# Rows of silu(gate) times up turned in 32x32 blocks by VectorE and placed by DMA, and an earlier load of the first gate half

## The diff under test

In all units but the last, VectorE turns the 32x32 blocks of `arow` into `a_block` (`block_a`), SyncE stores them to `a_blocks` in HBM and loads them back at their places into `raw_aT` with four transfers (`turn_a` of SyncE); `a_high` and `a_low` read them from there instead of PSUM, and TensorE's `turn_a` is called for the last unit alone. The load of the first gate half is issued at the beginning of the last chunk, ahead of that chunk's key and value stores.

```diff
--- before.py
+++ after.py
@@ -79,6 +79,7 @@
 
     k_cols = nc.dram_tensor("k_cols", [P, CHUNKS, QUADS, W // QUADS], F32, kind="Internal").ap()
     p_blocks = nc.dram_tensor("p_blocks", [OWN_CHUNKS * HEADS // 2, P, 2 * DENSE], F32, kind="Internal").ap()
+    a_blocks = nc.dram_tensor("a_blocks", [UNITS - 1, P, OWN_CHUNKS * FW], F32, kind="Internal").ap()
     far_rows = nc.dram_tensor("far_rows", [HEADS, OWN_Q, DIL, HD], F32, kind="Internal").ap()
     far_stats = nc.dram_tensor("far_stats", [HEADS, OWN_Q, DIL, 2], F32, kind="Internal").ap()
 
@@ -162,10 +163,15 @@
 
     mT, x_own = row(begin("ret_w"), ("mT", [2, KT, OWN], F32R), ("x_own", [OWN_CHUNKS, DM], F32))
     down_w = sb("down_w", [P, 2, 2, 2, DM], F32R, begin("ret_w"))
-    x1, h2, gain_mix, gain_post, row_sq, h2T, down_raw, silu, arow, aT = row(
+    x1, h2, gain_mix, gain_post, row_sq, h2T, down_raw, silu, arow, aT, a_block, raw_aT = row(
         after("mixrow"), ("x1", [OWN_CHUNKS, DM], F32), ("h2", [OWN_CHUNKS, DM], F32), ("gain_mix", [DM], F32),
         ("gain_post", [DM], F32), ("row_sq", [DM], F32), ("h2T", [2, KT, OWN], F32R), ("down_raw", [2, 2, DM], F32),
-        ("silu", [2, FW], F32), ("arow", [2, OWN_CHUNKS, FW], F32), ("aT", [2, 2, 2, OWN], F32R))
+        ("silu", [2, FW], F32), ("arow", [2, OWN_CHUNKS, FW], F32), ("aT", [2, 2, 2, OWN], F32R),
+        ("a_block", [2, QUADS, FW // P, OWN_CHUNKS, QUAD], F32), ("raw_aT", [2, QUADS, FW // P, OWN_CHUNKS, QUAD], F32))
+
+    flat_aT = lambda j, part: aT[:, j % 2, part].rearrange("p f n -> p (f n)")
+
+    turned_a = lambda j: raw_aT[:, j % 2].rearrange("p q f a c -> p (f a) q c")
 
     ps = nc.alloc_psum_tensor("ps", [P, 8, 512], F32)
     PROJ, X, A = 0, 2, 4
@@ -185,7 +191,7 @@
         kfar_loaded f_done f_max f_exp f_sum f_turned f_copied fv_done f_masked f_out f_stored f_loaded stats_stored stats_loaded rqk_half m_max m_exp
         decay_loaded rs_done rs_used ro_done ret_centred ret_sq ret_var ret_root ret_done
         late_consts mix_turned mT_hi mT_lo y_done y_sq y_mean y_root x1_done x1_sq x1_mean x1_root h2_turned h2_hi h2_lo
-        d_hi d_lo gu_done silu_done act_done a_rows a_hi a_lo down_done o_sq o_gained o_mean o_root out_done stored""".split()
+        d_hi d_lo gu_done silu_done act_done a_blocked a_stored a_loaded a_rows a_hi a_lo down_done o_sq o_gained o_mean o_root out_done stored""".split()
     S = {n: nc.alloc_semaphore(n) for n in sem_names}
     att_done = [nc.alloc_semaphore(f"att_done{a}") for a in range(OWN_CHUNKS)]
     x_loaded = [nc.alloc_semaphore(f"x_loaded{i}") for i in range(2)]
@@ -396,6 +402,8 @@
                 if i == FIRST_FAR - 1:
                     sp.wait_ge(S["k_stored"], 16 * QUADS * (i + 1))
                     sp.dma_start(kT[:, 0], k_cols[:, FAR_CHUNKS]).then_inc(S["kT_loaded"], 16)
+                if i == CHUNKS - 1:
+                    load_raw(2 * P_GATE)
                 if i >= FIRST_FAR:
                     c = chunk(i)
                     if i == CHUNKS - 2:
@@ -423,7 +431,6 @@
 
             sp.wait_ge(S["k_stored"], 16 * QUADS * CHUNKS)
             sp.dma_start(kT_far[:, 0:2], k_cols[:, 0:2]).then_inc(S["kfar_loaded"], 16)
-            load_raw(2 * P_GATE)
             sp.wait_ge(S["v_stored"], 16 * QUADS * FAR_CHUNKS)
             for n in range(3):
                 load_v_far(n)
@@ -468,13 +475,26 @@
                     sp.wait_ge(S["w_lo"], 2 * (P_FFN + 1) + 1 + j)
                 sp.dma_start(down_raw[:, j % 2], D["down"][j]).then_inc(down_loaded[j % 2], 16)
 
+            def turn_a(j):
+
+                sp.wait_ge(S["a_blocked"], 2 * j + 2)
+                sp.dma_start(a_blocks[j], a_block[:, j % 2]).then_inc(S["a_stored"], 16)
+                if j >= 2:
+                    sp.wait_ge(S["a_lo"], j - 1)
+                sp.wait_ge(S["a_stored"], 16 * (j + 1))
+                blocks = a_blocks[j].rearrange("(q c) (b x) -> b c q x", q=QUADS, b=QUADS)
+                for b in range(QUADS):
+                    sp.dma_start(raw_aT[b * QUAD:(b + 1) * QUAD, j % 2].rearrange("p q f a c -> p q (f a c)"), blocks[b]).then_inc(S["a_loaded"], 16)
+
             for j in range(2, UNITS):
                 load_raw(2 * (P_FFN + j))
                 load_raw(2 * (P_FFN + j) + 1)
                 if j == 2:
                     load_down(0)
                 load_down(j - 1)
+                turn_a(j - 2)
             load_down(UNITS - 1)
+            turn_a(UNITS - 2)
             for a in range(OWN_CHUNKS):
                 for half in range(2):
                     n = slice(half * 512, (half + 1) * 512)
@@ -813,8 +833,6 @@
 
             def turn_a(j):
                 pe.wait_ge(S["act_done"], GU_AT[j, 1] + 1)
-                if j >= 1:
-                    pe.wait_ge(S["a_lo"], j)
                 for a in range(OWN_CHUNKS):
                     for f in range(2):
                         last = nc.tensor.transpose(ps[:, 7, (2 * f + a) * P:(2 * f + a + 1) * P], arow[:, j % 2, a, f * P:(f + 1) * P], ident)
@@ -846,7 +864,6 @@
                 own(P_FFN, h2T, "gu_done", 1, GU_BANK(0, 1), half * KT // 2, (half + 1) * KT // 2)
             for j in range(1, UNITS):
                 gate_up(j, 0)
-                turn_a(j - 1)
                 gate_up(j, 1)
                 if j + 1 < UNITS:
                     down(j - 1)
@@ -1175,10 +1192,15 @@
                 nc.scalar.activation(silu[:, o % 2], ps[:, GU_BANK(j, a), 0:FW], ACT.Silu, scale=rstd[:, 2 + a:3 + a]).then_inc(S["silu_done"], 1)
 
             def a_high(j):
-                act.wait_ge(S["a_rows"], j + 1)
                 if j >= 2:
                     act.wait_ge(S["down_done"], 2 * (j - 1))
-                copy(aT[:, j % 2, 0], ps[:, 7].rearrange("p (f n) -> p f n", f=2)).then_inc(S["a_hi"], 1)
+                if j == UNITS - 1:
+                    act.wait_ge(S["a_rows"], 1)
+                    src = ps[:, 7]
+                else:
+                    act.wait_ge(S["a_loaded"], 16 * QUADS * (j + 1))
+                    src = turned_a(j)
+                copy(flat_aT(j, 0), src).then_inc(S["a_hi"], 1)
 
             gated(0, 0)
             gated(0, 1)
@@ -1589,16 +1611,22 @@
             def gated(j, a):
                 o = GU_AT[j, a]
                 dve.wait_ge(S["silu_done"], o + 1)
-                if j >= 2:
-                    dve.wait_ge(S["a_rows"], j - 1)
                 V.scalar_tensor_tensor(arow[:, j % 2, a], ps[:, GU_BANK(j, a), FW:], rstd[:, 2 + a:3 + a], silu[:, o % 2], ALU.mult, ALU.mult).then_inc(S["act_done"], 1)
 
             def a_low(j):
                 dve.wait_ge(S["a_hi"], j + 1)
-                V.tensor_tensor(aT[:, j % 2, 1], ps[:, 7].rearrange("p (f n) -> p f n", f=2), aT[:, j % 2, 0].bitcast(F32), ALU.subtract).then_inc(S["a_lo"], 1)
+                V.tensor_tensor(flat_aT(j, 1), ps[:, 7] if j == UNITS - 1 else turned_a(j), flat_aT(j, 0).bitcast(F32), ALU.subtract).then_inc(S["a_lo"], 1)
+
+            def block_a(j, a):
+                dve.wait_ge(S["act_done"], GU_AT[j, a] + 1)
+                if j >= 2:
+                    dve.wait_ge(S["a_stored"], 16 * (j - 1))
+                V.transpose(a_block[:, j % 2, :, :, a], arow[:, j % 2, a].rearrange("p (f b c) -> p b f c", b=QUADS, c=QUAD)).then_inc(S["a_blocked"], 1)
 
             gated(0, 0)
             gated(0, 1)
+            block_a(0, 0)
+            block_a(0, 1)
             split(2 * (P_FFN + 2))
             split_down(0)
             for j in range(1, UNITS):
@@ -1609,7 +1637,11 @@
                 if j + 1 < UNITS:
                     split(2 * (P_FFN + j + 1) + 1)
                 split_down(j)
+                if j + 1 < UNITS:
+                    block_a(j, 0)
                 gated(j, 1)
+                if j + 1 < UNITS:
+                    block_a(j, 1)
             a_low(UNITS - 1)
             dve.wait_ge(S["post_in"], 16)
             for a in range(OWN_CHUNKS):
```

## The computation

```python
h   = rms_norm(x, g_pre_mix)
rq, rk, rv, rg, aq, ak, av = split(h @ w_in)
mix = concat(groupnorm(retention(rq, rk, rv)) * silu(rg), dilated_attention(aq, ak, av)) @ w_out
x   = x + rms_norm(mix, g_post_mix)
h   = rms_norm(x, g_pre_ffn)
f   = (silu(h @ w_gate) * (h @ w_up)) @ w_down        # w_gate, w_up: 1024 x 2816
x   = x + rms_norm(f, g_post_ffn)
```

## The kernel as it stood

| what | value |
|---|---|
| time, median of 3 | 592.65 us |
| the profiled execution: time, span of the slowest core | 589.51 us, 587.6 us |
| spans of the cores | 579.6 to 587.6 us |
| busy: TensorE, VectorE, ScalarE | 574.1 us (98%), 331.3 us (56%), 262.7 us (45%) |
| feed-forward stage, 450 to 500 us: TensorE, VectorE, ScalarE | 50.00, 27.12, 24.26 us of 50 |
| waits of TensorE for another engine over 0.5 us | 4.8 us (VectorE, `ret_w`), 1.2 us (VectorE, `qz`) |
| SyncE issues the load of the first gate half | at 297.03 us; it lands 11.35 us after the issue |
| last key chunk: turned by VectorE, stored by DMA | 286.67 us, 297.02 us |
| VectorE ends the first half of the `P_RQK` panel, which frees the buffer | 289.29 us |

### Its profile

The page is one execution under the profiler, slowest core; times in us unless marked ns, Lnnn a source line. Parts: engine busy times, 40 slices in busy tenths (PEclk is TensorE's granted clock), DMA queues, the critical chain, the costliest instruction groups (busy, mean ns, idle before and its releaser), DMA issues.

```text
span 587.6 us, 8517 instructions; the slowest of 8 cores (579.6 to 587.6 us)
## 1 busy us (share of the span) xinstructions
PE 574.1 (98%) x3336; PEld 476.4 (81%) x3336; DVE 331.3 (56%) x637; ACT 262.7 (45%) x419; POOL 18.6 (3%) x30
## 2 busy tenths in 40 slices
PE   9999999999999999999996999999999999999996
PEld 7878888888888887888885888788888888888884
DVE  5885445543565346532659546868864454566424
ACT  5787323433334233422545523466755444455322
POOL 0010000000000000000000002100000000000000
PEclk9999999999999999999999899999999999999998
DMA  8965445343334333425979425594754455554001
GB/s 235 336 195 126 122 103 154 124 128 107 108 108 127 89 109 108 125 55 156 327 215 261 135 57 156 139 362 162 265 203 175 156 210 215 214 210 194 27 0 73
DMA packets 39384, 93.60 MB, mean 159 GB/s; under 512 B 9008, under 2 KB 22576, under 8 KB 33456
## 3 DMA queue, kind: packets, MB, share of 16 engines
q1 hardware_dynamic: 36944, 92.87, 49.4%
q10 hardware_dynamic: 2400, 0.18, 0.3%
HBM read 82.53 MB, written 10.50 MB: 158 GB/s over the span
## 4 chain that ended last, share of the span: by engine, by line
PE 85%; DVE 6%; DMA 5%; SPq 2%; issue 1%; ACT 1%; DVEq 0%; POOLq 0%; POOL 0%
PE ps L493 71%; PE ps L528 6%; DMA raw_k<-in_k_tiles 2%; DMA raw<-in_gate_halves 2%; PE ps L571 2%; DMA k_cols<-k_out 1%; PE ps L500 1%; DVE ring L1304 1%; SPq L351 1%; PE ps L709 1%; PE ps L549 1%; PE ps L820 1%; PE ps L726 1%; PE ps L694 0%; DVE ring L1231 0%
## 5 line engine op out<-in xcount | busy, mean ns | idle before, releaser
L493 PE MATMUL ps<-ring,hT 128*128 128x512 f32 x672 | 159.9, 393 | 0.0
L493 PEld LDWEIGHTS ps<-ring,hT 128*128 128x128 f32 x672 | 124.1, 188 | 27.4 <-issue 2.1
L493 PE MATMUL ps<-ring,h2T 128*128 128x512 f32 x528 | 124.7, 392 | 0.3 <-DVE h2T L1562 0.3
L493 PEld LDWEIGHTS ps<-ring,h2T 128*128 128x128 f32 x528 | 98.2, 188 | 20.5 <-DVE h2T L1562 0.5
L493 PE MATMUL ps<-ring,hT_own 128*128 128x512 f32 x288 | 71.3, 401 | 0.5 <-DVE ring L1304 0.3
L864 ACT ACTIVATE ring<-raw,firsts 128x512 fp32r<-128x512 f32 x104 | 67.0, 714 | 8.9 <-DMA raw<-in_gate_halves 6.5
L1231 DVE SCALAR_TENSOR_TENSOR ring<-raw,firsts,ring 128x512 fp32r<-128x512 f32 x96 | 65.6, 746 | 6.7 <-ACT ring L864 6.5
L493 PEld LDWEIGHTS ps<-ring,hT_own 128*128 128x128 f32 x288 | 53.8, 191 | 12.6 <-issue 1.6
L493 PE MATMUL ps<-down_w,aT 128*128 128x512 f32 x264 | 62.0, 390 | 0.0
L493 PEld LDWEIGHTS ps<-down_w,aT 128*128 128x128 f32 x264 | 49.4, 188 | 10.6 <-DVE aT L1598 0.5
L1175 ACT ACTIVATE silu<-ps,rstd 128x256 f32<-128x256 f32 x22 | 10.4, 474 | 84.7 <-PE ps L493 81.7
(11 more groups left out here) (188 smaller groups left out, 591.6 us busy)
## 6 DMA issues: line engine op xcount, KB each, us to landing
raw<-in_ffn_halves SPq DMA_DIRECT2D x20, 1024.0 KB, 5.2
down_raw<-in_down SPq DMA_DIRECT2D x11, 1024.0 KB, 7.2
xin<-in_x SPq DMA_DIRECT2D x16, 512.0 KB, 4.1
xT<-in_xT SPq DMA_DIRECT2D x14, 512.0 KB, 4.7
k_cols<-k_out SPq DMA_DIRECT2D x64, 64.0 KB, 1.8
raw<-in_out_halves SPq DMA_DIRECT2D x4, 1024.0 KB, 5.1
v_rows<-v_out SPq DMA_DIRECT2D x40, 64.0 KB, 2.2
v_far<-v_rows SPq DMA_DIRECT2D x8, 320.0 KB, 8.9
```

What stands on the lines that cost most here:

```text
L493: last = nc.tensor.matmul(dst, stationary(s, k), moving(m, k), start=start and k == ks[0] and n == 0, stop=stop and k == ks[-1] and n == 2)
```

## On the chip

New time over old: 1.0076, so slower.

The changed kernel takes 597.03 us (median of 4 runs, 596.48 to 599.16) against 592.76 us of the kernel before on the same chip: 1.0076 times, 95% interval 1.0056 to 1.0096. Run again on another chip it took 1.0111 times (1.0090 to 1.0132), 596.63 against 590.18 us. The profiled execution has spans of 589.5 to 594.7 us; core 5 is the slowest there, core 2 was before. A few runs, in which the cores of one die were granted a lower clock, are left out of every ratio.

What follows compares the result with a forecast made beforehand. The prediction took TensorE to bound the feed-forward stage. Its terms, -3.6 us for transposes, +2 for stalls and -3 for the earlier load, summed to -4.6, so 588.0 us, range 582.5 to 596.0.

Steps and rivals of the forecast that it cites:

- ten sets of transposes less save 3.6 us: Feed-forward units: four transposes hold TensorE 0.36 us per unit; ten units lose them, 3.6 us saved on the critical path.
- The new loop: Feed-forward units: 8.4 us of ScalarE and VectorE plus 8 us round trip, 16.4 us against TensorE's about 16.4 us.
- 2 us of stall in all: Feed-forward units: 1.5 us of stall charged in unit 0, which has no down product between, and 0.5 for the rest.
- The trip as a fixed number: Feed-forward units: round trip put at about 6.5 us undisturbed, about 8 behind each unit's two 1 MB weight loads.
- What a stall costs was taken as its length: Feed-forward units: stalls entered the sum as 1.5 us in unit 0 and 0.5 us for the rest.
- The earlier load saves 4.8 us: First gate half: loading at about 289.5 instead of 297.4 should mostly remove TensorE's 4.83 us wait for VectorE.
- less 2 us for the key stores and the far keys' load: Earlier gate load: last key stores and far keys' load queue behind 1 MB, charged 2 us; 3 us gain remain.
- The way to the other side: Feed-forward units: trip of 9.5 us, every unit waits 1.5 us, 15 us against 6.6 saved, 601 us; chance of slower 0.22.

## Review

### Why the prediction was wrong

The prediction was 588.0 us (582.5 to 596.0), faster; measured were 597.03 us against 592.76, slower by 4.3 us. The main cause: the round trip of the turned rows passes the weight loads. In each unit its store of 256 KB lands only when about 2 MB of weights issued ahead of it have drained, 5.5 us instead of 2.1, so the loop from one copy of the turned rows to the next (weight splits and block turns, store, loads) takes 17.2 to 18.5 us, longer than the 16.3 us that TensorE needs for a unit, and TensorE waits in most units (8 of 10 on core 2, 11.8 us). With the wait for the trip taken away, and all its transfers kept, the kernel took 579.3 us (0.9807 of before); with half of those weights (the down weights from unit 2 on) not loaded, 585.69 us beside 596.63 us for the changed kernel on the same chip, with a store of 2.1 us.

Step by step:

- *TensorE is the bound of the units, and ten sets of transposes less save 3.6 us.* Right, and a little small: with the wait for the trip taken away a unit takes 16.32 us against 16.80, which is 4.8 us in ten units; the 0.36 us read from one unit should have been 0.48.
- *The new loop is 8.4 us of ScalarE and VectorE plus a trip of 8 us, just even with TensorE; 2 us of stall in all.* This is the step that failed: the trip was sized too small. The 8.4 us were met (8.4). The trip took 8.7 to 10.1 us, 5.2 to 6.6 of them the store; its price of 2.1 us came from a place with 0.5 MB issued ahead of it, and the 2 MB of weights were charged 1.5 us for the whole trip. In a loop that is even with the bound every tenth counts in each unit: the units take 17.62 us on average from the first down product to the tenth. On core 2 TensorE waited 4.7 us in the first unit, where 1.5 was charged, and 7.1 us in the others, where 0.5 was.
- *The trip as a fixed number.* Its form was wrong too. With the rows taken ahead of the split of the down weights, which shortens the engines' part by 3.2 us (8.4 to 5.2), the kernel took 599.37 us (1.0152): the store, issued earlier, just took 8.9 us. The two weight loads were seen as a small addition to the trip; they are a link of the loop, as the rows' copy and the weight split behind it release them.
- *What a stall costs was taken as its length.* After 4.73 us of idle time in the first unit the next 24 matmuls of core 2 took 8.12 instead of 5.60 us, with a granted clock of 0.83 from 405 to 425 us against 1.00 before: 2.5 us on top.
- *The earlier load saves 4.8 us, less 2 us for the key stores and the far keys' load that then stand behind it.* The mechanism was right, the size too small: with the load alone put earlier the kernel took 583.59 us against 590.46, 6.9 us less. Two things were missed. The charge of 2 us had no ground: the key stores stand ahead of the load (287.73 us, the load at 290.35), as the code has them, and the far keys' load behind it landed in 4.6 us (6.1 before) with no wait of TensorE for it. And the wait of 4.83 us had a cost in clock of its own: behind it 12 matmuls of 512 columns took 3.94 us and now take 3.03, and the granted clock of 323 to 345 us on core 2 was 0.88 and is 1.00 with the load alone put earlier.
- *The way to the other side, a trip of 9.5 us in every unit, 601 us, at 0.22.* It is nearly what happened; the evidence, a loop put at 16.4 against 16.4 us, asked for more than 0.22.

The two parts together: about 7 us gained by the load, and 11 to 13 us lost by the rows (the ratios 1.0076 and 1.0111 of both parts against 0.9885 of the load alone, of some 590 us).

Not settled: in the profiled execution all cores also reach the far scores late (1.0 us on core 2, 4.8 us on core 5), in code that is not changed, with a granted clock of 0.92 to 0.95 in the first 60 us against 1.00 before. On another chip the changed kernel had 1.00 there, and was as slow; so it isn't what makes the kernel slower, and why it fell was not tried.

### What to carry to other kernels

A round trip through HBM that replaces work on the bound engine is a loop with everything that stands in order on its way, and the loop's length is compared with one unit of the bound engine: where they come out even, expect a loss. A long stall also cost more here than its length, as 2.5 us of slower matmuls followed 4.73 us of idle time. Take the latency of a small transfer from a place with the same transfers in front of it; 2.1 us behind 0.5 MB was 5.5 us behind 2 MB. And before moving the store to another queue or earlier in time, ask which transfers it shares the DMA engines with.

### What the runs showed that was not expected

- A 256 KB store issued on ScalarE's queue, while 2 MB issued on SyncE's queue were in flight, moved nearly nothing (6 packets of about 144) for 4.3 us, until the other queue had run out. The stores there landed in 5.9 us (median), against 5.5 us on SyncE's queue itself.
- Issued 3.2 us earlier relative to the weights (with the rows taken ahead of the split of the down weights), the store ended at the same distance from them: the loads that wait for it left 9.8 against 9.5 us behind the issue of the down load.
- 5.2 MB of extra traffic in the units cost nothing that can be seen where nobody waited for it: 16.32 us for a unit.
